# Decay exponents of the mixer rounds: from matrix products on TensorE to a running sum, subtractions and a sign mask on VectorE and GpSimd

## The chip, the cores and the metric

The kernel runs on one core of one Trainium2 chip. The metric is the device time of one execution, in microseconds (us). Three runs of the kernel before gave a median of 1232.65 us (1231.58 to 1233.64).

The engines are named as in the profile: PE is TensorE (PEld its weight loads), DVE is VectorE, ACT is ScalarE, POOL is GpSimd, SP is SyncE, which here only starts transfers. Each engine runs its own instructions in order, and waits on semaphores for the others.

## The reference, cut to what matters

One layer: a conditioned RMSNorm, a combined projection, two linear recurrences (retention and HGRN2, 4 heads each), an output projection, and a mixture of experts. The change is in the HGRN2 recurrence. Per chunk it needs the running sum `b` of `log f` over the frames, and exponentials of differences of it:

```python
def hgrn2_chunk(S, q, k, v, logf):
    L = q.shape[1]
    b = jnp.cumsum(logf, axis=1)
    inter = jnp.einsum('blhk,bhkv->blhv', q * jnp.exp(b), S)
    causal = jnp.tril(jnp.ones((L, L), dtype=bool))
    diff = b[:, :, None] - b[:, None, :]
    dec = jnp.exp(jnp.where(causal[None, :, :, None, None], diff, -jnp.inf))
    A = jnp.einsum('blhk,bmhk,blmhk->bhlm', q, k, dec)
    intra = jnp.einsum('bhlm,bmhv->blhv', A, v)
    bl = b[:, -1]
    k_dec = k * jnp.exp(bl[:, None] - b)
    S_new = jnp.exp(bl)[..., None] * S + jnp.einsum('blhk,blhv->bhkv', k_dec, v)
    return S_new, intra + inter
```

There are 1024 prompt frames and 32 sample frames, 4 heads, 128 channels per head.

## The kernel before, in words

The program has five phases, one after another: conditioning, mixers, output projection with routing, experts, combination. The mixers phase is four **rounds**, one for each pair of heads (a retention head and an HGRN2 head), over the same instructions.

A round has two parts. In the first, PE projects four blocks of columns for all 1056 frames (`turned_piece`, 12 pieces of 24 matmuls), while ACT and DVE split the next weights into a high and a low part and make `log_f`, `hk`, `hq` and the gates. In the second, nine **tiles** go through a software pipeline: tile 0 is the 32 sample frames, tiles 1 to 8 are 128 prompt frames each. Every engine's order is written out by hand as a loop `for i in range(NT + 2)`, NT = 9, and each name below is a function on one engine; at step i:

- PE: `exponents(i)`, the first half of `project(i)` (q, k, v of the tile; 24 matmuls of 512 columns in all), `scores(i-1)`, `turn_out(i-2)`, `retention_scores(i-1)`, the second half of `project(i)` with `turn_log(i+1)` ahead of its last three matmuls, `mix(i-1)`. At steps 2 and 5 also `condition` (64 small matmuls).
- ACT: `squares_of(i-2)`, `decays(i)`, `normalise(i-2)`, `copies(i-1)`, `wide_levels(i-1)`, `log_high(i+1)`, `values(i)`, `decayed_keys(i)`, a transfer of a finished tile.
- DVE: `state(i-2)`, `scored(i-1)`, `gated(i-2)`, `queries(i)`, `keys(i)`, `log_low(i+1)`, `rotary(i)`.
- POOL: `refine(i-2)`, four operations on two elements per partition.

The exponents of a tile are made in four steps. PE transposes the tile of `log_f` (`turn_log`, L934); ACT copies it as a high part (`log_high`, L732); DVE makes the low part (`log_low`, L1106); PE multiplies both by a constant table `steps` of nine 128x128 matrices of zeros and ones (`exponents`, L952 and L953), so that every column of the result is one sum of `log f` over a stretch of frames: the sum up to a frame, the sum from it to the tile's end, and for seven levels (64, 32, ... 1) the sum between a frame and the reference frame of its block. The result lies in PSUM, in ps_lv, ps_d and the projection bank that is free just then. ACT takes the exponential (`decays`, L739, L740, L743) into `decay`, and DVE multiplies it into the queries and keys (`queries` L1114 to L1118, `keys` L1129), which `scores` multiplies with one another.

Since the exponents occupy ps_lv and a projection bank, `scores(i)` also waits until `decays(i+1)` has read them (`exp_done`). The table comes from HBM at the phase's start, through the memory of `decay` (L609), and DVE rounds it (L1086).

## Time and profile before

| what | value |
|---|---|
| median of three runs | 1232.65 us |
| span of the profiled execution (first to last instruction) | 1229.3 us |
| PE busy over the span | 1092.9 us (89%) |
| DVE, ACT, POOL busy | 708.3, 601.9, 106.0 us |
| mixer rounds, from the first busy piece to the last tile | about 68 to 635 us of the span |
| distance between two rounds (starts of `decays(0)`, 250.82 and 392.52 us) | 141.7 us |

The profiled execution's time is known by its span; the median of the runs is 3.35 us above it. Busy time of PE is that of its records, in which neighbours overlap: a matmul of 512 columns is recorded with about 395 ns, and the next starts about 221 to 235 ns later. So the distance between starts tells what PE's work costs, not the mean duration. An engine's idle time is shown in square brackets behind a row, with what ended it.

### The profile page before, as it was taken

How to read it: one execution, taken by the hardware profiler on the slowest of the kernel's cores; microseconds unless marked ns; L12 is line 12 of the kernel's file. 1: busy time of each engine (PE TensorE's matmuls, PEld its weight loads, DVE VectorE, ACT ScalarE, POOL GpSimd, SP SyncE). 2: the span in 40 equal slices, each digit the busy share in tenths (PEclk: the TensorE clock that was granted, in tenths of full speed). 3: DMA queues.
4: the chain of work that ended last, by engine and by line, in shares of the span. 5: the costliest groups of instructions: out<-in, count | busy, mean ns of one | idle time of the engine just before them, and what ended most of it. 6: DMA issues, size and time to landing. Idle time of an engine off the chain costs nothing. (4 is left out here: it accounts for less than half of the span.)

```text
span 1229.3 us, 26353 instructions
## 1 busy us (share of the span) xinstructions
PE 1092.9 (89%) x8820; PEld 896.2 (73%) x8821; DVE 708.3 (58%) x1321; ACT 601.9 (49%) x1226; POOL 106.0 (9%) x237
## 2 busy tenths in 40 slices
PE   4689999999999999999949999549999998999936
PEld 4588788977898778977837878337887776778722
DVE  4623555245632565326645675777996774767538
ACT  5534445334553444534453222156886674767433
POOL 0000000000000000000000011120011001100150
PEclk9799999999999999999969999659999999999968
DMA  8532222141221321223227341469999996989465
GB/s 334 200 92 74 80 83 60 36 140 53 68 70 55 97 79 35 65 74 118 82 64 218 103 155 60 139 201 337 392 393 359 310 332 218 367 314 353 187 245 206
DMA packets 202399, 210.53 MB, mean 171 GB/s; under 512 B 15612, under 2 KB 169076, under 8 KB 202036
## 3 DMA queue, kind: packets, MB, share of 16 engines
q1 hardware_dynamic: 183120, 177.25, 43.3%
q0 software_dynamic: 5712, 18.23, 4.1%
q10 hardware_dynamic: 13492, 13.96, 3.2%
q8 instruction: 58, 0.95, 0.3%
q14 instruction: 17, 0.14, 0.0%
HBM read 185.32 MB, written 24.08 MB: 170 GB/s over the span
## 5 line engine op out<-in xcount | busy, mean ns | idle before, releaser
L2007 DVE TENSOR_TENSOR experts_w_lo<-all_raw_more,experts_w_hi 128x2048 fp32r<-128x2048 f32 x48 | 108.3, 2287 | 7.2 <-ACT experts_w_hi L1888 7.2
L2007 DVE TENSOR_TENSOR experts_w_lo<-all_raw,experts_w_hi 128x2048 fp32r<-128x2048 f32 x48 | 109.5, 2284 | 4.9 <-ACT experts_w_hi L1888 4.9
L910 PE MATMUL early_ps_proj<-mixers_w_hi,early_h_hi 128*128 128x512 f32 x256 | 106.4, 416 | 2.5 <-ACT mixers_decay L743 2.5
L2175 PE MATMUL experts_ps_g<-experts_w_hi,experts_x_hi 128*128 128x512 f32 x256 | 104.8, 409 | 2.3 <-DVE experts_x_lo L2013 2.3
L912 PE MATMUL early_ps_proj<-mixers_w_hi,early_h_lo 128*128 128x512 f32 x256 | 101.3, 396 | 0.0
L2177 PE MATMUL experts_ps_g<-experts_w_hi,experts_x_lo 128*128 128x512 f32 x256 | 101.1, 395 | 0.0
L2176 PE MATMUL experts_ps_g<-experts_w_lo,experts_x_hi 128*128 128x512 f32 x256 | 100.9, 394 | 0.0
L911 PE MATMUL early_ps_proj<-mixers_w_lo,early_h_hi 128*128 128x512 f32 x256 | 100.7, 394 | 0.0
L1184 DVE TENSOR_TENSOR mixers_qd_t<-mixers_turned,early_tables 128x128 f32<-128x128 f32 (+1 forms) x36 | 10.1, 281 | 152.6 <-ACT mixers_turned L791 135.3
L1888 ACT ACTIVATE experts_w_hi<-all_raw 128x2048 fp32r<-128x2048 f32 x48 | 91.5, 1910 | 3.0 <-DMA all_raw<-in_W_up_e_dram 2.1
L1888 ACT ACTIVATE experts_w_hi<-all_raw_more 128x2048 fp32r<-128x2048 f32 x48 | 91.6, 1912 | 1.3 <-DMA all_raw_more<-in_W_up_e_dram 0.7
L1082 DVE TENSOR_TENSOR mixers_w_lo<-all_raw,mixers_w_hi 128x1024 fp32r<-128x1024 f32 x24 | 28.6, 1221 | 74.3 <-ACT mixers_w_hi L693 74.3
L2175 PEld LDWEIGHTS experts_ps_g<-experts_w_hi,experts_x_hi 128*128 128x128 f32 x256 | 48.8, 190 | 14.8 <-issue 4.7
L910 PEld LDWEIGHTS early_ps_proj<-mixers_w_hi,early_h_hi 128*128 128x128 f32 x256 | 48.3, 189 | 14.1 <-issue 3.2
L1513 PE MATMUL output_ps_o<-output_w_lo,output_o_hi 128*128 128x512 f32 (+1 forms) x144 | 58.0, 403 | 0.0
L1512 PE MATMUL output_ps_o<-output_w_hi_in_more,output_o_hi 128*128 128x512 f32 (+1 forms) x108 | 45.7, 423 | 12.5 <-DVE output_o_lo L1543 12.5
L2177 PEld LDWEIGHTS experts_ps_g<-experts_w_hi,experts_x_lo 128*128 128x128 f32 x256 | 48.6, 190 | 10.8
L912 PEld LDWEIGHTS early_ps_proj<-mixers_w_hi,early_h_lo 128*128 128x128 f32 x256 | 48.1, 188 | 11.2
L2176 PEld LDWEIGHTS experts_ps_g<-experts_w_lo,experts_x_hi 128*128 128x128 f32 x256 | 48.8, 191 | 9.1
L911 PEld LDWEIGHTS early_ps_proj<-mixers_w_lo,early_h_hi 128*128 128x128 f32 x256 | 48.5, 190 | 8.6
L2194 PE MATMUL experts_ps_y<-experts_w_hi,experts_h_hi 128*128 128x512 f32 x128 | 52.4, 409 | 0.4 <-DVE experts_h_lo L2041 0.4
L673 POOL TENSOR_TENSOR mixers_norm<-mixers_norm 128x2 f32<-128x2 f32 (+1 forms) x36 | 6.9, 192 | 523.1 <-ACT mixers_mean_sq L774 523.1
(365 smaller groups left out, 2816.9 us busy)
## 6 DMA issues: line engine op xcount, KB each, us to landing
all_raw_more<-in_W_down_e_dram SPq DMA_DIRECT2D x128, 256.0 KB, 6.0
all_raw<-in_W_gate_e_dram SPq DMA_DIRECT2D x96, 256.0 KB, 4.8
all_raw<-in_W_up_e_dram SPq DMA_DIRECT2D x96, 256.0 KB, 5.9
all_raw<-in_W_in_dram SPq DMA_DIRECT2D x32, 512.0 KB, 4.6
all_raw<-in_W_ada_dram SPq DMA_DIRECT2D x32, 512.0 KB, 5.0
condition_w_ada_in<-in_W_ada_dram SPq DMA_DIRECT2D x4, 2048.0 KB, 11.9
all_raw_more<-in_W_gate_e_dram SPq DMA_DIRECT2D x32, 256.0 KB, 7.4
all_raw_more<-in_W_up_e_dram SPq DMA_DIRECT2D x32, 256.0 KB, 7.6
```

The costliest lines, as they stand in the source:

```text
L910: pe.matmul(out, xhi, whi, start=(k == 0), stop=False)
L911: pe.matmul(out, xhi, wlo, start=False, stop=False)
L912: last = pe.matmul(out, xlo, whi, start=False, stop=(k == KD - 1))
L1082: dve.tensor_tensor(low_of(u), raw[:, u % 4], f32(high_of(u)), ALU.subtract).then_inc(lo_done, 1)
L1512: pe.matmul(out, hi, w_hi[k][:, at], start=(k == 0), stop=False)
L1513: pe.matmul(out, hi, w_lo[:, k, at], start=False, stop=False)
L1888: act.activation(w_hi[:, 2 * p:2 * p + 2], raw_pair[p], ACT.Copy).then_inc(hi_done, 1)
L2007: dve.tensor_tensor(w_lo[:, 2 * p:2 * p + 2], raw_pair[p], f32(w_hi[:, 2 * p:2 * p + 2]), ALU.subtract).then_inc(lo_done, 1)
L2175: pe.matmul(out, x_hi[:, k, :], w_hi[:, c, at], start=(k == 0), stop=False)
L2176: pe.matmul(out, x_hi[:, k, :], w_lo[:, c, at], start=False, stop=False)
L2177: ins = pe.matmul(out, x_lo[:, k, :], w_hi[:, c, at], start=False, stop=(k == KD - 1))
L2194: pe.matmul(ps_y[:, m_, :], h_hi[:, f, :], w_hi[:, 8 + f, at], start=(f == 0), stop=False)
```

## The change

The table `steps`, its transfer and its rounding go, and with them `turn_log`, `log_high`, `log_low` and `exponents`. In their place DVE makes a running sum of `log f` over the tile in one scan (`run`), POOL makes the eight differences (`spans`: one against the tile's last frame, seven against the reference frames of the levels), DVE clears the sign bit of the seven (`sizes`), and ACT takes exp(-x) of all eight in one instruction, and exp of the running sum itself (`decays`). For the 32-frame tile POOL makes six differences. `scores` no longer waits for `exp_done`. `run_f` and `span` have one buffer each: `run(i+1)` and `spans(i+1)` wait for `decays(i)`.

```diff
-        steps = sb("steps", [P, 9, P], F32R)
-        lf_hi = sb("lf_hi", [P, P], F32R)
-        lf_lo = sb("lf_lo", [P, P], F32R)
+        run_f = sb("run_f", [P, P])
+        span = sb("span", [P, 8, P])
...
@@ sync
-            sp.dma_start(decay.rearrange("p c l -> p (c l)"), a["consts"][:, N_KEPT + N_TABLES:])\
-              .then_inc(fetched, 16)
...
@@ gpsimd
+                def spans(i):
+
+                    w = frames(i)
+                    pool.wait_ge(sum_done, n[9] + (i + 1))
+                    pool.wait_ge(exp_done, n[9] + i)
+                    b = run_f[:, 0:w]
+                    pool.tensor_tensor(span[:, 0, 0:w], b, b[:, w - 1:w].broadcast_to([P, w]), ALU.subtract)
+                    for c, h in enumerate(LEVELS, 1):
+                        if 2 * h > w:
+                            continue
+                        pairs = b.rearrange("p (b l) -> p b l", l=2 * h)
+                        last = pool.tensor_tensor(span[:, c, 0:w].rearrange("p (b l) -> p b l", l=2 * h), pairs,
+                                                  pairs[:, :, h - 1:h].broadcast_to([P, w // (2 * h), 2 * h]), ALU.subtract)
+                    last.then_inc(level_done, 1)
+
+                spans(0)
                 for i in range(NT + 2):
                     if i >= 2:
                         refine(i - 2)
+                    if i + 1 < NT:
+                        spans(i + 1)
@@ scalar
-                def log_high(i):
-
-                    w = frames(i)
-                    act.wait_ge(lft_done, n[9] + (i + 1))
-                    act.wait_ge(d_done, n[9] + i)
-                    act.activation(lf_hi[0:w, :], ps_tr[0:w, 3, :], ACT.Copy).then_inc(lfh_done, 1)
-
                 def decays(i):
                     w = frames(i)
                     act.wait_ge(d_done, n[9] + (i + 1))
                     act.wait_ge(kl_done, n[9] + i)
                     act.wait_ge(ql_done, n[9] + i)
-                    act.activation(decay[:, 8, 0:w], ps_cum[:, 0:w], ACT.Exp)
-                    act.activation(decay[:, 4:8, 0:w], ps_d[:, :, 0:w], ACT.Exp)
-                    front = ps_p[(i + 1) % 2].rearrange("p (c l) -> p c l", l=P)
-                    for lo, hi in [(0, 4)] if w == P else [(0, 1), (3, 4)]:
-                        last = act.activation(decay[:, lo:hi, 0:w], front[:, lo:hi, 0:w], ACT.Exp)
+                    act.activation(decay[:, 8, 0:w], run_f[:, 0:w], ACT.Exp)
+                    for lo, hi in [(0, 8)] if w == P else [(0, 1), (3, 8)]:
+                        last = act.activation(decay[:, lo:hi, 0:w], span[:, lo:hi, 0:w], ACT.Exp, scale=-1.0)
                     last.then_inc(exp_done, 1)
...
@@ tensor
-                    parts = [(ps_cum[:, 0:w], steps[0:w, 8, 0:w]), (ps_d[:, :, 0:w], steps[0:w, 4:8, 0:w])]
-                    parts += [(front[:, lo:hi, 0:w], steps[0:w, lo:hi, 0:w])
-                              for lo, hi in ([(0, 4)] if w == P else [(0, 1), (3, 4)])]
-                    for out, table in parts:
-                        pe.matmul(out, lf_hi[0:w, :], table, start=True, stop=False)
-                        last = pe.matmul(out, lf_lo[0:w, :], table, start=False, stop=True)
-                    last.then_inc(d_done, 1)
...
                     pe.wait_ge(ql_done, n[9] + (i + 1))
-                    pe.wait_ge(exp_done, n[9] + min(i + 2, NT))
                     pe.wait_ge(ah_done, n[9] + i)
...
@@ vector
-            dve.wait_ge(fetched, 16)
-            dve.tensor_copy(steps[:, :, :], decay[:, :, :]).then_inc(cleared, 1)
+            dve.wait_ge(cleared, 1)
...
+                def run(i):
+
+                    w = frames(i)
+                    if i == 0:
+                        dve.wait_ge(logf_done, n[1] + 1)
+                    dve.wait_ge(exp_done, n[9] + i)
+                    dve.tensor_tensor_scan(run_f[:, 0:w], s.const("ones", 0, w), log_f[:, at(i):at(i) + w], 0.0,
+                                           ALU.mult, ALU.add).then_inc(sum_done, 1)
+
+                def sizes(i):
+
+                    w = frames(i)
+                    dve.wait_ge(level_done, n[9] + (i + 1))
+                    lo = 1 if w == P else 3
+                    size = span[:, lo:8, 0:w].bitcast(I32)
+                    dve.tensor_scalar(size, size, 0x7FFFFFFF, None, ALU.bitwise_and).then_inc(d_done, 1)
...
                 for u in range(2, 8):
                     split(u, n[8])
-                log_low(0)
+                run(0)
+                sizes(0)
...
                     if i + 1 < NT:
-                        log_low(i + 1)
+                        run(i + 1)
                     if 0 < i < NT:
                         rotary(i)
+                    if i + 1 < NT:
+                        sizes(i + 1)
                     if i == NT - 2:
                         split_next(0)
```

How the order moves. On DVE, in a middle tile, the rows of before from the keys to the state of the tile before the last (names behind L are tiles; in brackets what a row waits for):

```order
L1129 TENSOR_TENSOR mixers_k_lv<-mixers_decay,mixers_hk 128x1024
L1105 REGISTER_ALU
L1106 TENSOR_TENSOR mixers_lf_lo<-mixers_ps_tr,mixers_lf_hi 128x128 [waits mixers_lfh_done]
L1213 TENSOR_TENSOR mixers_qk_cos<-mixers_qkv,early_tables 128x256 [waits mixers_rot_done,mixers_v_done]
L1213 TENSOR_TENSOR mixers_qk_sin<-mixers_qkv,early_tables 128x256
L1219 TENSOR_TENSOR mixers_rot<-mixers_qk_cos,mixers_qk_sin 128x2x64 [waits mixers_kdec_done,mixers_roped]
L1220 TENSOR_TENSOR mixers_rot<-mixers_qk_cos,mixers_qk_sin 128x2x64
L1153 ISA [waits mixers_s_done,mixers_o_done]
L1153 SCALAR_TENSOR_TENSOR mixers_s_prompt<-mixers_s_prompt,early_tables,mixers_ps_s 128x128
```

The same place of the changed kernel (the scan is listed as SCALAR_TENSOR_TENSOR into run_f):

```order
L1098 TENSOR_TENSOR mixers_k_lv<-mixers_decay,mixers_hk 128x1024
L1067 SCALAR_TENSOR_TENSOR mixers_run_f<-all_consts_sb,mixers_log_f 128x128 [waits mixers_exp_done]
L1183 TENSOR_TENSOR mixers_qk_cos<-mixers_qkv,early_tables 128x256 [waits mixers_rot_done,mixers_v_done]
L1183 TENSOR_TENSOR mixers_qk_sin<-mixers_qkv,early_tables 128x256
L1189 TENSOR_TENSOR mixers_rot<-mixers_qk_cos,mixers_qk_sin 128x2x64 [waits mixers_kdec_done,mixers_roped]
L1190 TENSOR_TENSOR mixers_rot<-mixers_qk_cos,mixers_qk_sin 128x2x64
L1073 REGISTER_ALU
L1076 TENSOR_SCALAR mixers_span<-mixers_span 128x896 [waits mixers_level_done]
L1123 ISA [waits mixers_s_done,mixers_o_done]
L1123 SCALAR_TENSOR_TENSOR mixers_s_prompt<-mixers_s_prompt,early_tables,mixers_ps_s 128x128
```

DVE's low part has become the scan, and behind the rotary there is a new instruction that waits for POOL, with the state and everything later queued behind it.

On POOL, in a middle tile, the rows of before from one refinement of the norm to the next:

```order
L673 TENSOR_TENSOR mixers_norm<-mixers_norm 128x2 [waits mixers_seed_done]
L674 REGISTER_ALU
L675 TENSOR_TENSOR mixers_norm<-mixers_norm,mixers_mean_sq 128x2 [waits mixers_norm_step]
L676 REGISTER_ALU
L678 TENSOR_SCALAR mixers_norm<-mixers_norm 128x2 [waits mixers_norm_step]
L679 REGISTER_ALU
L680 TENSOR_TENSOR mixers_norm<-mixers_norm 128x2 [waits mixers_norm_step]
L672 REGISTER_ALU
L673 TENSOR_TENSOR mixers_norm<-mixers_norm 128x2 [waits mixers_seed_done]
```

The same place of the changed kernel, from the last step of a refinement on:

```order
L674 TENSOR_TENSOR mixers_norm<-mixers_norm 128x2 [waits mixers_norm_step]
L679 REGISTER_ALU
L682 TENSOR_TENSOR mixers_span<-mixers_run_f 128x128 [waits mixers_exp_done,mixers_sum_done]
L687 TENSOR_TENSOR mixers_span<-mixers_run_f 128x128 x7
L667 TENSOR_TENSOR mixers_norm<-mixers_norm 128x2 [waits mixers_seed_done]
L668 REGISTER_ALU
L669 TENSOR_TENSOR mixers_norm<-mixers_norm,mixers_mean_sq 128x2 [waits mixers_norm_step]
L670 REGISTER_ALU
L672 TENSOR_SCALAR mixers_norm<-mixers_norm 128x2 [waits mixers_norm_step]
```

Eight operations on 128 elements per partition stand between two refinements, where none stood.

## Rows read from the trace of the kernel before

**Rows 1.** The page: busy time of the engines over the span.

```profile
PE 1092.9 (89%) x8820; PEld 896.2 (73%) x8821; DVE 708.3 (58%) x1321; ACT 601.9 (49%) x1226; POOL 106.0 (9%) x237
```

**Rows 2.** Timeline of ACT (start us, us, engine line op): starts of `decays`.

```profile
250.82 0.20 ACT L739 ACTIVATE mixers_decay<-mixers_ps_lv 128x32 f32<-128x32 f32 x1
255.72 0.28 ACT L739 ACTIVATE mixers_decay<-mixers_ps_lv 128x128 f32<-128x128 f32 x1 [3.11 <-PE early_ps_proj L953]
264.31 0.25 ACT L739 ACTIVATE mixers_decay<-mixers_ps_lv 128x128 f32<-128x128 f32 x1
...
288.82 0.26 ACT L739 ACTIVATE mixers_decay<-mixers_ps_lv 128x128 f32<-128x128 f32 x1
...
299.02 0.26 ACT L739 ACTIVATE mixers_decay<-mixers_ps_lv 128x128 f32<-128x128 f32 x1
...
332.17 0.26 ACT L739 ACTIVATE mixers_decay<-mixers_ps_lv 128x128 f32<-128x128 f32 x1
...
392.52 0.20 ACT L739 ACTIVATE mixers_decay<-mixers_ps_lv 128x32 f32<-128x32 f32 x1
```

**Rows 3.** Timeline of DVE, a middle tile.

```profile
291.20 0.29 DVE L1184 TENSOR_TENSOR mixers_qd_t<-mixers_turned,early_tables 128x128 f32<-128x128 f32 x1 [4.75 <-ACT mixers_turned L791]
...
295.65 0.28 DVE L1106 TENSOR_TENSOR mixers_lf_lo<-mixers_ps_tr,mixers_lf_hi 128x128 fp32r<-128x128 f32 x1
...
296.85 0.28 DVE L1220 TENSOR_TENSOR mixers_rot<-mixers_qk_cos,mixers_qk_sin 128x128 f32<-128x128 f32 x1
```

**Rows 4.** Timeline of ACT, the same tile.

```profile
297.17 0.40 ACT L823 ACTIVATE mixers_k_dec<-mixers_rot,mixers_kd_col 128x128 f32<-128x128 f32 x1 [1.94 <-DVE mixers_rot L1220]
297.30 0.39 ACTq L862 DMA_DIRECT2D o_scratch<-mixers_o_out  x1
297.74 0.28 ACT L765 ACTIVATE mixers_squares<-mixers_ps_o 128x128 f32<-128x128 f32 x1 [0.16 <-issue]
```

**Rows 5.** Timeline of PE, the same tile.

```profile
290.15 0.25 PE L973 MATMUL mixers_ps_lv<-mixers_q_lv,mixers_k_lv 128*32 128x64 f32 x2 [0.84 <-issue]
...
295.99 0.33 PE L952 MATMUL mixers_ps_lv<-mixers_steps,mixers_lf_hi 128*128 128x128 f32 x1
...
297.24 0.40 PE L910 MATMUL early_ps_proj<-mixers_w_hi,early_h_hi 128*128 128x512 f32 x1
```

**Rows 6.** Timeline of DVE, the first two tiles of a round.

```profile
252.76 0.27 DVE L1106 TENSOR_TENSOR mixers_lf_lo<-mixers_ps_tr,mixers_lf_hi 128x128 fp32r<-128x128 f32 x1
...
260.95 0.27 DVE L1106 TENSOR_TENSOR mixers_lf_lo<-mixers_ps_tr,mixers_lf_hi 128x128 fp32r<-128x128 f32 x1
```

**Rows 7.** Groups of POOL by form (busy us, mean ns | idle before).

```profile
L675 POOL TENSOR_TENSOR mixers_norm<-mixers_norm,mixers_mean_sq 128x2 f32<-128x2 f32 x32 | 6.2, 195 | 2.5
...
L1406 POOL MEMSET output_no_token<- 128x480 int32 x1 | 0.5, 497 | 4.6 <-POOLq L467 4.6
L661 POOL MEMSET mixers_a_hg<- 128x256 f32 x1 | 0.3, 312 | 69.7 <-issue 69.7
```

**Rows 8.** Timeline of POOL, two steps of a refinement.

```profile
289.00 0.19 POOL L673 TENSOR_TENSOR mixers_norm<-mixers_norm 128x2 f32<-128x2 f32 x1 [10.08 <-ACT mixers_mean_sq L774]
289.27 0.19 POOL L675 TENSOR_TENSOR mixers_norm<-mixers_norm,mixers_mean_sq 128x2 f32<-128x2 f32 x1
```

**Rows 9.** Groups of DVE and ACT by form.

```profile
L1136 DVE TENSOR_SCALAR mixers_hk<-mixers_hk,early_bound 128x1056 f32<-128x1056 f32 x4 | 3.1, 764 | 0.0
L1129 DVE TENSOR_TENSOR mixers_k_lv<-mixers_decay,mixers_hk 128x1024 f32<-128x1024 f32 x32 | 39.0, 1217 | 0.0
...
L1725 DVE TENSOR_TENSOR_SCAN output_first<-all_consts_sb,output_n_of 128x16 f32<-128x16 f32 x1 | 0.3, 256 | 0.0
...
L757 ACT ACTIVATE mixers_log_f<-mixers_log_f 128x1056 f32<-128x1056 f32 x4 | 4.3, 1085 | 0.0
```

**Rows 10.** Stretches: PE, PEld, DVE, ACT, POOL busy, granted clock, DMA.

```profile
29.13:32.54 3.41, 1.47 (x11) 1.06 (x10) 2.26 (x5) 2.41 (x5) 0.00 (x0) 0.97 1.06 412
32.54:35.96 3.42, 1.77 (x8) 1.37 (x7) 0.34 (x1) 0.44 (x1) 0.00 (x0) 0.50 1.05 378
```

More of the change, by code:

```diff
@@ L73 @@
               k_decay=2 * HEADS, s_decay=2 * HEADS)
-LATE = dict(steps=(len(LEVELS) + 2) * P)
-CONSTS = {**KEPT, **TABLES, **LATE}
+CONSTS = {**KEPT, **TABLES}
 N_KEPT, N_TABLES = sum(KEPT.values()), sum(TABLES.values())
-AT = {name: at for part in (KEPT, TABLES, LATE) for name, at in zip(part, np.cumsum([0, *part.values()]).tolist())}
+AT = {name: at for part in (KEPT, TABLES) for name, at in zip(part, np.cumsum([0, *part.values()]).tolist())}
 def width(i):
@@ L109, in constants @@
     c["own_block"] = m // 32 == l // 32
-    between = lambda ref: ((m > ref) & (m <= l)) | ((m > l) & (m <= ref))
-    c["steps"] = np.stack([m > l, *(between(l // (2 * h) * (2 * h) + h - 1) for h in LEVELS), m <= l], 1)
     c["iota"] = np.broadcast_to(np.arange(NE), (P, NE))
@@ L651, in _ @@
             late_stores(R - 1)
-            sp.wait_ge(fetched, 16 * 7)
+            sp.wait_ge(fetched, 16 * 6)
         @block.gpsimd
@@ L904, in project @@
                     for k in range(4 * half, 4 * half + 4):
-                        if k == 7 and i + 1 < NT:
-                            turn_log(i + 1)
                         xhi, xlo = s.h_hi[:, k, at(i):at(i) + w], s.h_lo[:, k, at(i):at(i) + w]
@@ L925, in project_sample @@
                     last.then_inc(proj_done, 1)
-                def turn_log(i):
-                    w = frames(i)
-                    if i == 0:
-                        pe.wait_ge(logf_done, n[1] + 1)
-                    pe.wait_ge(lfl_done, n[9] + i)
-                    pe.wait_ge(ar_done, n[9] + max(i - 1, 0))
-                    pe.transpose(ps_tr[0:w, 3, :], log_f[:, at(i):at(i) + w], ident).then_inc(lft_done, 1)
-                def exponents(i):
-                    w = frames(i)
-                    pe.wait_ge(lfl_done, n[9] + (i + 1))
-                    pe.wait_ge(exp_done, n[9] + i)
-                    pe.wait_ge(v_done, n[9] + i)
-                    pe.wait_ge(masked_done, n[9] + max(i - 1, 0))
-                    pe.wait_ge(ahc_done, n[8] + max(i - 2, 0))
-                    if i == 0:
-                        pe.wait_ge(t_read, n[12] + 12)
-                        pe.wait_ge(cleared, 2)
-                    front = ps_p[(i + 1) % 2].rearrange("p (c l) -> p c l", l=P)
-                    parts = [(ps_cum[:, 0:w], steps[0:w, 8, 0:w]), (ps_d[:, :, 0:w], steps[0:w, 4:8, 0:w])]
-                    parts += [(front[:, lo:hi, 0:w], steps[0:w, lo:hi, 0:w])
-                              for lo, hi in ([(0, 4)] if w == P else [(0, 1), (3, 4)])]
-                    for out, table in parts:
-                        pe.matmul(out, lf_hi[0:w, :], table, start=True, stop=False)
-                        last = pe.matmul(out, lf_lo[0:w, :], table, start=False, stop=True)
-                    last.then_inc(d_done, 1)
                 def scores(i):
@@ L1051, in _ @@
                         project_sample()
-                    if i == 0 or 1 < i < NT:
-                        exponents(i)
-                    if i == 0:
-                        turn_log(1)
-                    elif i < NT:
+                    if 0 < i < NT:
                         project(i, 0)
-                    if i == 1:
-                        exponents(1)
                     if i in (2, 5):
```

21 lines of the change are left out of this document (6 added, 15 removed).

## The prediction, made before the changed kernel ran

> **What bounds the kernel now.** I read the page first. PE is busy 89% of the span [rows 1], so it seems that work taken from PE is time gained. The reader should not stop there, for the busy share is a mean, and the change touches only the tile part of the four mixer rounds. So I went on to the timelines of one middle tile, engine by engine.
>
> ACT's timeline shows when `decays` starts in each tile of a round: 250.82, 255.72, 264.31, and so on to 332.17 us for the ninth, and 392.52 for the first of the next round [rows 2]. The plainest step, 288.82 to 299.02, takes 10.20 us. Following the waits through it gives a closed ring. `decays` starts at 288.82; ACT goes on to `normalise` and `copies`, and DVE starts `scored` at 291.20, which ended 4.75 us of idling for that copy: 2.38 us. DVE works without a gap to the low part at 295.65 (4.45 us) and to the end of `rotary` at 296.85 + 0.28 = 297.13 (1.48 us) [rows 3]. ACT takes `decayed_keys` up at 297.17, where it had waited 1.94 us for it, issues a transfer, starts the squares at 297.74 and the next `decays` at 299.02 (1.89 us) [rows 2, 4]. 2.38 + 4.45 + 1.48 + 1.89 = 10.20, with nothing left over. PE is not in this ring. It waits for it: `scores` stands 0.84 us before 290.15, a wait for `decays` [rows 5]. What PE itself needs in such a tile is 10.20 - 0.84 = 9.36 us.
>
> Other steps of the round are longer (two carry `condition` on PE, one two more transfers on ACT, one a weight split). From the third tile to the ninth the round takes 332.17 - 264.31 = 67.86 us, 11.31 a step [rows 2].
>
> **What the change removes.** On PE, six matmuls of `exponents`, 295.99 to 297.24 = 1.25 us a tile [rows 5], one transpose (I take 0.11, half the spacing of a pair of small ones, and it decides nothing), and the 0.84 us wait. PE's need falls to about 8.0 us a tile. This lies beside the ring, not in it, so it is worth nothing while the ring is the longer one. In the ring, DVE loses the low part, 0.20 us. ACT loses the high part, which stood in an idle stretch. The table's transfer and rounding at the phase's start (once) lie beside PE's first pieces: I cost them at nothing, at most a us.
>
> **What it puts in.** The next tile's `decays` now waits for a chain that starts where the low part stood, at 295.65, behind `keys`. Its parts:
> - The scan of 128 elements. A scan of 16 took 0.256 us [rows 9]; with 112 elements more at the rate of the 1024-element product (1.217 us, 1.2 ns an element at most) it is 0.39; the low part of 128 took 0.28 [rows 3]. I take 0.35, between 0.28 and 0.55.
> - Hand-overs between engines: rotary to `decayed_keys` took 0.04 us [rows 3, 4]. I take 0.10, 0.10 and 0.04 for the three.
> - P, the eight differences on POOL.
> - The mask over 896 elements. The 1056-element scalar operation took 0.764 [rows 9]; scaled, 0.65 to 0.68. I take 0.68. If it ran at the rate of the two-input product (1217 ns for 1024) it would be 1.07, and the sum below 0.39 x 32 = 12 us more.
>
> So P + 0.35 + 0.10 + 0.10 + 0.68 + 0.04 = P + 1.27. `rotary`, `decayed_keys` and the squares run beside P. `decays` itself changes little: one instruction of 1024 elements, 1.06 us by the 1085 ns of 1056 [rows 9], in place of two of 512. The ring becomes 2.38 + 4.45 + 1.27 + P = 8.10 + P. Against the plain tile it breaks even at P = 2.1; against the round's mean step of 11.31 at P = 3.2, because with a longer ring the extra work of `condition` and of the split hides under it.
>
> **P.** The page has no operation of POOL on two large inputs. A two-element one takes 0.195 us [rows 7], and two in a row, with a wait between, start 0.27 us apart [rows 8]. Filling memory costs POOL (497 - 312)/(480 - 256) = 0.83 ns an element [rows 7]. If a difference of 128 cost only that for all three streams together, it would take 0.195 + 0.105 = 0.30 us; if each of its two reads and its write cost as much, and the 0.08 us between neighbours stayed, 0.195 + 0.08 + 0.32 = 0.60. Eight make 2.4 to 4.8 us. No row is nearer to one end, so I take the middle: 0.45 each, P = 3.6 alone.
>
> POOL then runs while DVE does the four products and sums of `rotary`, some 1.28 us of the 1.48 after 295.65 [rows 3]. Whether the two slow each other no row shows, as POOL's few operations are too small. The bounds are 0 and 1.28 us on P; I take 0.6, about half. So P = 4.2 where `rotary` runs beside it, and 3.6 for tile 1 (call it P0), which has none.
>
> The Trainium skill (GPSIMD Engine Reference, 3.1 Elementwise) gives 2.6 cycles an element for a two-input operation at 1.2 GHz. An estimate from that page for 126 elements more than the two of rows 7 is 0.27 + 0.195 = 0.47 us, by which the sum below would be 4 to 5 us higher.
>
> **The sum, per round.** Head: `decays(1)` started at 255.72; now it starts at 252.76 [rows 6] + 1.27 + P0 = 254.03 + P0, a shift of P0 - 1.69. From it to the end of `keys(1)` are 260.95 - 255.72 = 5.23 us [rows 2, 6], so the next step is 6.50 + P where it was 8.59: P - 2.09. Six more steps: 6 x (8.10 + P) - 67.86 = 6P - 19.26. Together P0 + 7P - 23.04, which is 3.6 + 29.4 - 23.0 = +10.0 us a round and +39.8 us in four (the four rounds repeat at 141.7 us). Tile 0's six small differences are made under PE's last piece. After the ninth `decays` the tail has the same work on PE, and I count it as equal.
>
> The sum is made on the profiled span: 1229.3 + 39.8 = 1269.1, and with the 3.35 us between that span and the median of the runs, 1272.5 us. The steady step should be 12.3 us, of which PE works 8.0 and stands 4.3.
>
> **Rivals.**
> - *POOL and DVE exclude each other.* P is 3.6 + 1.28 = 4.88: 4 x (3.6 + 34.2 - 23.0) = +59 us, 1291.5 us. Against it: it is the full bound of a cost that nothing here has shown. The Trainium skill (SBUF, Who interferes with whom) states just this, that a VectorE instruction with two SBUF inputs and a GpSimd instruction that reads SBUF block one another for a whole instruction; `rotary` consists of such. No row of this trace shows it.
> - *POOL slow as well.* 0.60 us each and the full 1.28: P0 = 4.8, P = 6.1, 4 x (4.8 + 42.6 - 23.0) = +97 us, 1330 us. For it, the reference frames are read as repeated elements in blocks down to two.
> - *The other side: POOL keeps up.* 0.30 us each, no interference: P = 2.4, 4 x (19.2 - 23.0) = -15 us, 1217 us. PE's 8.0 us stay under the ring of 10.5, so it can't gain more by this way. It decides at 0.36 us an operation: below it the kernel is faster. For it speaks the 0.83 ns; against it, that this is the lower bound of both unknowns.
> - *Even.* 0.36 us each, or a little more with a shorter ring elsewhere: 1232 us.
> - *PE's clock falls.* PE will stand 4.3 us in every tile. In the conditioning phase, after the stretch from 29.13 to 32.54 us, in which PE was busy 1.47 us, the granted clock went from 0.97 to 0.50, that is from 2.4 to 1.2 GHz [rows 10]. If PE ran a whole tile at 1.2 GHz, its 8.0 us would be up to 16.0, longer than the ring by 3.7; over 24 steps +89 on top of the forecast, 1361 us. Against it: PE's slower work first fills its own idle time, and then it no longer stands.
>
> That the change doesn't do what it says I set aside: the order shows the matmuls gone and the new operations in place.
>
> **How the numbers follow.** The forecast, 1272.5 us, gets 0.50, with a range of its own of 1250 to 1290 us. Full exclusion 0.20, slow POOL 0.10, the clock 0.04, the gain 0.11, even 0.05. About 0.2% (2.5 us) is what a measurement of this kernel can tell from no change; so slower 0.84, same 0.05, faster 0.11. The range that should hold the time 8 times in 10 is 1240 to 1320 us: its low end is reached with 0.38 us an operation and no interference (4 x (24.3 - 23.0) = +5, 1238 us), its high end takes in full exclusion with 0.53 us an operation; it leaves out the gain and most of the two dearest cases.
>
> **What would show it.** On POOL's timeline, eight differences in 3.6 us for tile 1 and about 4.2 later, their starts 0.45 apart, wider while DVE is in `rotary`. On DVE, a wait before the mask for POOL, about 3 us in each middle tile. On ACT, starts of `decays` 12.3 us apart, all waiting for the mask, none for PE. On PE, no stop before the first score matmul, but one before `turn_out`, and less busy time in the rounds at the same clock. The forecast is wrong if a difference takes under 0.36 us or over 0.6, if `decays` is held by the squares (then `rotary` or `mix` is the late one), or if PE is the one without gaps.

## The result, and the profile after

| | before | after |
|---|---|---|
| median of four runs of each | 1232.9 us | 1272.34 us (1270.16 to 1275.88) |
| ratio, 95% interval | | 1.0316 (1.0291 to 1.0341) |
| span of the profiled execution | 1229.3 us | 1273.7 us |
| mean granted clock of TensorE | 0.946 | 0.916 |

The forecast was 1272.5 us, 0.2 us beside the median. That hit was luck: two of its terms were wrong by more than 20 us each, in opposite directions. How the runs showed this is the subject of what follows.

The page of the kernel after, its engines, and two of the 40-slice rows:

```profile
PE 1073.9 (84%) x8560; PEld 881.8 (69%) x8561; DVE 743.2 (58%) x1356; ACT 593.9 (47%) x1154; POOL 224.8 (18%) x517
...
PE   4688888988889887988875999719999998999946
...
PEclk8798999988999899998996998858999999999968
```

Beside [rows 1], PE lost 19.0 us of busy time, POOL gained 118.8, DVE 34.9. The last row is the one to stop at. The mixer rounds are the slices of 31.8 us from the fourth to the twenty-first, and in six of them the digit of the granted clock is an 8 (0.80 to 0.90; a 9 is 0.90 or more). The same row of the kernel before has a 9 in each slice from the third to the twentieth, and its tiles from 534.20 to 615.10 us ran at 1.00 throughout:

```profile
PEclk9799999999999999999969999659999999999968
```

One middle tile of the kernel after, DVE, POOL and ACT in order of time (start us, us, engine line op, idle before it in brackets). It answers [rows 2 to 4]:

```profile
608.58 0.29 ACT L745 ACTIVATE mixers_decay<-mixers_run_f 128x128 f32<-128x128 f32 x1
610.95 0.29 DVE L1154 TENSOR_TENSOR mixers_qd_t<-mixers_turned,early_tables 128x128 f32<-128x128 f32 x1 [3.12 <-ACT mixers_turned L794]
615.42 0.42 DVE L1067 TENSOR_TENSOR_SCAN mixers_run_f<-all_consts_sb,mixers_log_f 128x128 f32<-128x128 f32 x1
615.75 0.40 DVE L1183 TENSOR_TENSOR mixers_qk_cos<-mixers_qkv,early_tables 128x256 f32<-128x256 f32 x1
615.91 0.83 POOL L682 TENSOR_TENSOR mixers_span<-mixers_run_f 128x128 f32<-128x128 f32 x1 [6.03 <-DVE mixers_run_f L1067]
616.71 2.67 POOL L687 TENSOR_TENSOR mixers_span<-mixers_run_f 128x128 f32<-128x128 f32 x7
616.82 0.48 DVE L1190 TENSOR_TENSOR mixers_rot<-mixers_qk_cos,mixers_qk_sin 128x128 f32<-128x128 f32 x1
617.34 0.40 ACT L826 ACTIVATE mixers_k_dec<-mixers_rot,mixers_kd_col 128x128 f32<-128x128 f32 x1 [2.45 <-DVE mixers_rot L1190]
619.00 0.28 ACT L777 ACTIVATE mixers_mean_sq<-mixers_mean_sq,all_eps 128x2 f32<-128x2 f32 x1
619.41 0.63 DVE L1076 TENSOR_SCALAR mixers_span<-mixers_span 128x896 int32<-128x896 int32 x1 [2.11 <-POOL mixers_span L687]
620.07 0.31 ACT L745 ACTIVATE mixers_decay<-mixers_run_f 128x128 f32<-128x128 f32 x1 [0.79 <-DVE mixers_span L1076]
```

The ring is the predicted one. From `decays` to `scored` 2.37 us; to the scan 4.47; the scan and a hand-over 0.49; the eight differences from 615.91 to 619.38, 3.47; mask and hand-overs 0.69; in all 11.49 us. ACT had finished its squares at 619.28 and stood 0.79 us for the mask. So GpSimd is what this tile waits for. Not every tile shows it. Over the whole trace the waits of `decays` for the mask are (us, times)

```profile
  DVE mixers_span L1076: 26.2, 16
```

16 of 36; four of the others belong to the 32-frame tile, and in the remaining 16, as at 608.58 above, ACT comes straight from its squares. The ninth run takes this up.

The same eight differences at the head of a round, where no rotary product runs beside them:

```profile
114.22 0.40 POOL L682 TENSOR_TENSOR mixers_span<-mixers_run_f 128x128 f32<-128x128 f32 x1 [10.41 <-DVE mixers_run_f L1067]
114.58 2.57 POOL L687 TENSOR_TENSOR mixers_span<-mixers_run_f 128x128 f32<-128x128 f32 x7
117.18 0.63 DVE L1076 TENSOR_SCALAR mixers_span<-mixers_span 128x896 int32<-128x896 int32 x1 [3.04 <-POOL mixers_span L687]
119.54 0.32 PE L960 MATMUL mixers_ps_tr<-mixers_turned 128*32 128x32 f32 x2 [4.46 <-ACT mixers_turned L797]
```

114.22 to 117.15 is 2.93 us, 0.366 us a difference. The last row shows where PE's wait went: in this step it stands 4.46 us, for ACT's copy behind the first full tile's `decays`. What follows it is a clock of one half. Stretches of PE in the kernel after (PE busy, granted clock, DMA share, GB/s):

```profile
569.54:572.96 3.42, 0.00 (x0) 0.79 1.03 303
572.96:576.38 3.42, 2.39 (x7) 0.50 0.49 148
576.38:579.80 3.42, 3.42 (x13) 0.71 0.00 0
579.80:583.22 3.42, 3.42 (x18) 1.00 0.00 0
...
593.48:596.90 3.42, 1.83 (x63) 1.00 1.00 366
596.90:600.32 3.42, 2.27 (x9) 0.78 0.04 11
600.32:603.74 3.42, 3.42 (x16) 0.72 0.00 0
```

A clock of 0.50 is 1.2 GHz. Four such falls stand in the last round, at 569.54, 596.90, 631.10 and 655.04 us, each in or behind a slice in which PE was idle for a good part (two other such slices, at 607.16 with 1.15 us of PE's work in it and at 641.36 with 2.08, had none). What a fall does to PE's work is seen in the first round, in the starts of neighbouring matmuls of 512 columns:

```profile
121.24 0.63 PE L908 MATMUL early_ps_proj<-mixers_w_hi,early_h_hi 128*128 128x512 f32 x1
121.66 0.63 PE L909 MATMUL early_ps_proj<-mixers_w_lo,early_h_hi 128*128 128x512 f32 x1
```

0.42 us apart, and the twelve from 119.79 to 124.86 us take 5.07 us.

Now the prediction's own sum, with what the trace shows for its two unknowns: P0 = 2.93, P = 3.47. Per round 2.93 + 7 x 3.47 - 23.04 = +4.2 us, in four +16.7. Measured are +39.4 between the medians. Some 23 us come from elsewhere, and the starts of `decays` say where. A step is from one start to the next, a round its eight steps, the tail from the ninth start to the first of the next round; us:

| | steps of the last round | rounds, all four | three tails | start of `decays(0)` |
|---|---|---|---|---|
| before | 4.90, 8.59, 13.30, 11.20, 10.20, 12.11, 10.18, 10.37 | 325.1 | 181.1 | 108.95 |
| after | 6.16, 10.91, 12.95, 12.44, 11.49, 11.50, 11.21, 11.32 | 355.2 | 187.2 | 111.68 |

The 44.4 us between the two spans are 30.1 in the rounds, 6.1 in the tails, 2.7 ahead of them and 5.4 behind the last. The profiled execution after was itself the slowest of its four, 3.5 us over the median.

### The profile page after: what moved, and what is told of

The parts are those of the page before. It is cut to its first block and busy times, and to the rows that moved or that the text cites. A ratio compares the mean times of both kernels' runs of the same rounds, so it can differ in the third digit from the quotient of the medians.

```text
span 1273.7 us, 25938 instructions
## 1 busy us (share of the span) xinstructions
PE 1073.9 (84%) x8560; PEld 881.8 (69%) x8561; DVE 743.2 (58%) x1356; ACT 593.9 (47%) x1154; POOL 224.8 (18%) x517
## 5 line engine op out<-in xcount | busy, mean ns | idle before, releaser
L908 PE MATMUL early_ps_proj<-mixers_w_hi,early_h_hi 128*128 128x512 f32 x256 | 118.0, 461 | 0.0
L909 PE MATMUL early_ps_proj<-mixers_w_lo,early_h_hi 128*128 128x512 f32 x256 | 111.4, 435 | 0.0
L910 PE MATMUL early_ps_proj<-mixers_w_hi,early_h_lo 128*128 128x512 f32 x256 | 110.6, 432 | 0.0
L687 POOL TENSOR_TENSOR mixers_span<-mixers_run_f 128x128 f32<-128x128 f32 (+1 forms) x244 | 93.4, 416 | 0.0
L682 POOL TENSOR_TENSOR mixers_span<-mixers_run_f 128x128 f32<-128x128 f32 (+1 forms) x36 | 20.2, 562 | 342.9 <-DVE mixers_run_f L1067 342.9
L1804 POOL COPY experts_index<-experts_lists 128x1 int32 (+2 forms) x25 | 18.0, 718 | 278.7 <-PE experts_ps_x L2048 188.5
L1004 PE MATMUL mixers_ps_ot<-all_consts_sb,mixers_normed 128*128 128x128 f32 (+1 forms) x72 | 15.9, 306 | 59.2 <-ACT mixers_normed L785 59.2
L910 PEld LDWEIGHTS early_ps_proj<-mixers_w_hi,early_h_lo 128*128 128x128 f32 x256 | 54.6, 213 | 13.8
L908 PEld LDWEIGHTS early_ps_proj<-mixers_w_hi,early_h_hi 128*128 128x128 f32 x256 | 55.3, 216 | 12.5 <-issue 1.6
L909 PEld LDWEIGHTS early_ps_proj<-mixers_w_lo,early_h_hi 128*128 128x128 f32 x256 | 54.9, 214 | 10.6
```

The source lines that it names most:

```text
L687: last = pool.tensor_tensor(span[:, c, 0:w].rearrange("p (b l) -> p b l", l=2 * h), pairs, pairs[:, :, h - 1:h].broadcast_to([P, w // (2 * ...
L908: pe.matmul(out, xhi, whi, start=(k == 0), stop=False)
L909: pe.matmul(out, xhi, wlo, start=False, stop=False)
L910: last = pe.matmul(out, xlo, whi, start=False, stop=(k == KD - 1))
```

## The experiments

Each kernel was timed beside the kernel before, on one chip with the others of its group. The unchanged numbers were 1232.4 to 1234.8 us in the four groups. Two theories: *the ring* (the tile waits for GpSimd, and nothing else matters) and *the ring and the clock* (PE's new idle stretches also bring down its clock, and PE's slowed work then sets some steps).

**1. GpSimd's work twice.**

```diff
-                    pool.tensor_tensor(span[:, 0, 0:w], b, ...)
+                    for out in (spare, span):
+                        pool.tensor_tensor(out[:, 0, 0:w], b, ...)
...
```

> The kernel after, in which GpSimd makes the differences of each tile twice, first into a spare buffer that nobody reads, then into the one that is read. Ring theory (a tile waits for its own differences, all of GpSimd's time stands in the ring): each round grows by one more set at the first tile (2.93 us) and seven at the others (3.47 us each), 27.2 us, times 4 rounds 109 us: 1381 us, 1365 to 1400. Ring and clock together (the emptier TensorE is granted less clock in the rounds, and its own work then joins what is late): 5 to 30 us on top, 1385 to 1410, and the granted clock of the span falls below the 0.92 of the kernel after. Cover theory (part of GpSimd's time hides beside work that would be late anyway, so the differences cost less than their length): under 1360 us.

Measured: 1346.41 us (1345.46 to 1348.78), ratio 1.0919 (1.0897 to 1.094). That is 74 us over the kernel after, in the range of the cover theory and below those of the other two. The group of added differences:

```profile
L689 POOL TENSOR_TENSOR mixers_spare<-mixers_run_f 128x128 f32<-128x128 f32 x224 | 91.4, 442 | 0.0
```

The steps of the last round are 9.03, 12.64, 14.13, 14.97, 14.28, 14.36, 14.09, 14.15 us. Against the kernel after the first grew by 2.87 us, the whole of a set, and the seventh by 2.88, but the second by 1.7 and the third by 1.2. Over all four rounds the steps grew by 74.7 us where 109 were expected. Nearly half of the miss is a wrong length: the second set no longer runs beside `rotary`, so it takes 2.93 us (709.63 to 712.57) and not 3.47; that is 4 x 7 x 0.54 = 15 us. The other 19 lie in steps that were already late for something other than GpSimd (half of the full tiles of the kernel after show no wait for the mask), so that its extra time hid there. This is the first sign against the ring alone.

**2. PE kept busy.** The added matmuls write a bank that nobody reads.

```diff
+                    if i == 1:
+                        pe.wait_ge(t_read, n[12] + 12)
+                        fill(16)
+                    elif 2 < i < NT and i != 5:
+                        fill(8)
```

> The kernel after, with matmuls on TensorE whose results nobody reads, in its wait between the scores of a tile and the transposes of the tile before: 16 of 512 columns at the second tile, 8 at five of the later ones. At full clock 8 take about 1.7 us, where TensorE waits 2.4. Clock theory (part of the 40 us is TensorE's lower granted clock in the rounds, because it waits there now): the granted clock within the rounds comes back toward 1.00, the head of a round loses some 2.5 us and the two slow steps behind it some 2.7, about 5 us a round, 1252 us, 1245 to 1262. Ring theory alone (the clock costs nothing, since GpSimd and VectorE set the step): no change or some us slower, 1270 to 1280.

Measured: 1250.69 us (1249.73 to 1253.3), ratio 1.0144 (1.0123 to 1.0165), 21.6 us less than the kernel after, though PE does 224 matmuls more:

```profile
L1001 PE MATMUL early_ps_d<-mixers_w_hi,early_h_hi 128*128 128x512 f32 x224 | 57.9, 403 | 0.0
```

Its stretches behind the same point of the last round (columns as above):

```profile
552.52:555.94 3.42, 3.42 (x16) 1.00 1.03 298
555.94:559.36 3.42, 2.78 (x14) 1.00 0.54 160
559.36:562.78 3.42, 3.42 (x19) 1.00 0.00 0
```

and its matmuls in the second tile of the first round:

```profile
119.40 0.40 PE L910 MATMUL early_ps_proj<-mixers_w_hi,early_h_lo 128*128 128x512 f32 x1
119.63 0.40 PE L908 MATMUL early_ps_proj<-mixers_w_hi,early_h_hi 128*128 128x512 f32 x1
```

0.23 us apart; the same twelve, from 118.83 to 121.83, take 3.00 us. The clock is 1.00 from the head of the round to its end. The steps are 6.15, 9.81, 12.16, 11.42, 11.48, 11.50, 11.29, 11.29 us. The plain ones, from the fifth on, are those of the kernel after to 0.1 us; the second, third and fourth are 1.1, 0.8 and 1.0 us shorter, and the tails 60.9 to 61.1 instead of 62.4. All four rounds are alike to 0.03 us (85.10 to 85.13), where those of the kernel after differ by 2 us. The rounds sum to 340.5 us, 15.4 over before, where the prediction's sum with the measured P gave 16.7; the three tails are 1.8 us over before. So of the 17.3 us that are left over the kernel before, some 15 are the ring's, with GpSimd's true time. The clock cost 21.6 us: against the kernel after, the rounds of the two traces are 14.7 us shorter and three tails 4.3.

**5 and 6. The two halves of the filling.**

```diff
 # fifth run: the lines "elif 2 < i < NT and i != 5: fill(8)" left out
 # sixth run: the lines "if i == 1: ... fill(16)" left out
```

> The kernel after with the unread matmuls at the second tile alone (16 of 512 columns, once in a round, where TensorE waits 4.5 us for the first full tile's decays). The run with all of them came out 21.6 us under the kernel after. Theory of separate falls (each idle stretch of TensorE brings one fall of the clock, which costs in the steps right behind it): only the third step gets shorter, 10.9 to 9.8 us, and perhaps the fourth, so 4 to 9 us in all: 1266 us, 1262 to 1270, and the falls behind the fourth tile and at the end of a round stay. Theory of one cause (the emptiness at the head brings down what follows in the round): all of it, 1251 us, 1249 to 1255.

> The complement: the unread matmuls at tiles 3, 4, 6, 7 and 8 and none at the head. Theory of separate falls: the fall at the head stays (third step 10.9 us), the fifth step goes from 12.4 to 11.4 us and the stretch behind a round's last decays from 62.4 to 61.0 us: 10 to 17 us less than the kernel after, 1257 us, 1254 to 1263; with the run that has the head alone, the two savings add up to the 21.6 us of both, within 3 us. Theory of one cause at the head: 1268 to 1274 us.

Measured: 1262.54 us (1260.0 to 1264.02), ratio 1.0237 (1.0211 to 1.0263), and 1261.79 us (1260.21 to 1263.81), ratio 1.0238 (1.0211 to 1.0265): 9.8 and 10.5 us less than the kernel after, 20.3 together against 21.6 for both. The falls at the head and those of the later tiles are separate. (The expectations count the steps one higher: their third is the second here, their fifth the fourth.) With the head filled, the second step is 9.8 us in all rounds, and the fourth is still slow (12.1 to 13.5); with the steps filled, the second stays at 10.7 to 11.2, the fourth is 11.4 in three rounds and the tails 60.9 to 61.0. Both lie in the ranges of the theory of separate falls, the head's at its low end: the head's fall costs in the third step too (about 13.0 us with it, 12.1 without), which the expectation had only as a perhaps. The theory of one cause at the head is out.

**7. The differences on VectorE.**

```diff
+                    dve.wait_ge(sum_done, n[9] + (i + 1))
+                    b = run_f[:, 0:w]
+                    dve.tensor_tensor(span[:, 0, 0:w], b, b[:, w - 1:w].broadcast_to([P, w]), ALU.subtract)
...
-                    if i + 1 < NT:
-                        spans(i + 1)
```

> The kernel after with the eight differences on VectorE, right behind the running sum, and none on GpSimd. VectorE makes a tensor-tensor operation of 128 elements in about 0.25 to 0.29 us, so a set takes some 2.1 us. They then stand one behind the other with the rotary products (2.0 us) which in the kernel after ran beside GpSimd. Ring theory: 2.1+2.0 us, less the 0.5 us that VectorE and GpSimd cost each other, against 3.47 us: the plain step goes from 11.5 to 11.6 to 12.1 us, the first step of a round gets 0.8 us shorter: 1278 us, 1265 to 1292. Rival (GpSimd is what costs, VectorE would have had the room): under 1260 us.

Measured: 1282.2 us (1279.89 to 1286.63), ratio 1.0409 (1.0375 to 1.0444). A piece of DVE's timeline, where the differences and `rotary` now stand in a line:

```profile
633.61 0.43 DVE L1049 TENSOR_TENSOR_SCAN mixers_run_f<-all_consts_sb,mixers_log_f 128x128 f32<-128x128 f32 x1
634.07 0.29 DVE L1053 TENSOR_TENSOR mixers_span<-mixers_run_f 128x128 f32<-128x128 f32 x1
634.27 1.50 DVE L1058 TENSOR_TENSOR mixers_span<-mixers_run_f 128x128 f32<-128x128 f32 x7
635.68 0.42 DVE L1175 TENSOR_TENSOR mixers_qk_cos<-mixers_qkv,early_tables 128x256 f32<-128x256 f32 x1
...
636.69 0.28 DVE L1182 TENSOR_TENSOR mixers_rot<-mixers_qk_cos,mixers_qk_sin 128x128 f32<-128x128 f32 x1
636.89 0.62 DVE L1068 TENSOR_SCALAR mixers_span<-mixers_span 128x896 int32<-128x896 int32 x1
```

VectorE makes eight in 1.61 us (634.07 to 635.68), 0.20 each against GpSimd's 0.36 to 0.37, and its last rotary operation takes 0.28 us where it took 0.48 beside GpSimd. Yet the plain step is 12.07 to 12.28 us. The one that ends at 638.86 us reads: `decays` to `scored` 2.37, to the scan 4.66, to the end of `rotary` at 636.97 3.36, and from there the 1.89 us of keys and squares that closed the ring of before. The differences now stand ahead of `rotary`, so they push all that hangs on it; on GpSimd they ran beside it. My range held, but by another chain than the one I wrote, which had the signs as the last release. The faster engine gives the slower kernel: what an operation stands ahead of counts for more than how long it takes.

**8 and 9. The keys behind the decays**, in the kernel before and in the kernel after. The same edit of ScalarE's order in both:

```diff
-                    if i < NT:
-                        decayed_keys(i)
...
+                    if 1 <= i <= NT:
+                        decayed_keys(i - 1)
                     if i >= 2:
                         normalise(i - 2)
```

> The kernel before with one edit of order on ScalarE: the decayed keys of tile i-1 are made behind the decays of tile i. It takes out of the ring of before the 1.9 us in which ScalarE makes the keys and the squares behind the rotary products. TensorE's own work with the exponents, 9.36 us a tile, then bounds: the plain step goes from 10.2 to about 9.4 us, 7 steps and 4 rounds: 22 us less than before, 1211 us, 1200 to 1222. Rival (TensorE reads the decayed keys late and the wait moves there): 1228 to 1236. If it comes out near 1182 us, the gain of the fourth experiment is the order of ScalarE alone and owes nothing to the exponents that left TensorE.

> The kernel after with ScalarE's decayed keys moved behind the next decays, as in the eighth experiment. Ring theory: in the kernel after, GpSimd's differences end later than ScalarE's keys and squares, so the signs and not the keys release the decays. The move opens a part that no longer bounds: 1268 us, 1262 to 1275. Rival (the keys are still in the ring, and the 13 us that the move gave the kernel before come here too, since 20 of 36 decays show no wait for the signs): 1255 to 1262.

Measured: before with it, 1219.63 us (1217.81 to 1222.66), ratio 0.9891 (0.9865 to 0.9916); after with it, 1270.29 us (1267.38 to 1272.87), ratio 1.0292 (1.0258 to 1.0326), the same as the kernel after within what can be told. In the kernel before, `decayed_keys` is in the ring, and 13 us come out with it; in the kernel after GpSimd ends later than the keys and the squares, and the same edit does nothing. With it the waits of `decays` for the mask are

```profile
  DVE mixers_span L1076: 84.3, 28
```

28 of 36 instead of 16, and the kernel is no faster for it: single steps move (the third takes 13.7 us for 13.0, the fourth 11.5 for 12.4), but the plain step stays at 11.6 us. The gain before was 9 us short of the value I gave, though in its range: the plain step is 9.63 us, not 9.4, the step of 12.12 us did not move at all, and the tails grew from 60.4 to 61.7 us. The fourth experiment below, at 1182 us, is still 37 us under this version of before, so its gain is not ScalarE's order alone.

**3, 4, 11 and 12. GpSimd out of the ring.** The sum and the differences get two buffers, and VectorE makes the sum of tile i+1 before it takes up the scores of tile i-1, so that GpSimd works beside those.

```diff
-        span = sb("span", [P, 8, P])
+        span = sb("span", [P, 2, 8, P])
...
+                    if i + 1 < NT:
+                        run(i + 1)
                     if 1 <= i <= NT:
                         scored(i - 1)
...
-                    if i + 1 < NT:
-                        run(i + 1)
                     if 0 < i < NT:
                         rotary(i)
                     if i + 1 < NT:
                         sizes(i + 1)
```

The third run is this; the eleventh puts `sizes` ahead of `rotary`; the twelfth has the keys behind the decays; the fourth has both.

> The kernel after, with the running sum and the differences double-buffered: VectorE makes the sum of tile i+1 ahead of the mask of the scores of tile i-1, GpSimd its differences beside that, and the signs come last on VectorE, behind the rotary products. GpSimd's 3.47 us leave the ring. Ring theory: the step goes from 11.5 us to what the rest takes, about 10 to 10.3 us (2.4 us of copies and normalisation, 4.5 us of scores, low part and accumulation, the rest of VectorE's rotary work, signs 0.63, scan 0.42), 7 steps and 4 rounds: 34 to 42 us less, 1235 us, 1220 to 1245, which is about the kernel before. Clock theory: with the shorter steps TensorE is granted more clock again and the heads shorten too, 10 us more, 1225 us. Rival (GpSimd beside VectorE costs VectorE what the order gains): 1255 to 1272.

> As the kernel with early differences, but the signs stand ahead of the rotary products on VectorE, and ScalarE makes the decayed keys of tile i-1 behind the decays of tile i instead of ahead of them. So neither the rotary products nor the decayed keys lie between the masked scores and the next decays. Ring theory: the ring is then 2.4+4.5+0.6 us and hand-overs, below TensorE's own work of about 8 us a tile, so TensorE bounds the step at 8.2 to 9 us: 7 steps and 4 rounds of 2.5 to 3.3 us less than the kernel after, 70 to 92 us, 1190 us, 1175 to 1215. Rival (another release, such as the keys' decay for TensorE or the read-out of the tile before, takes the place): 1215 to 1250.

> The kernel with early differences (third experiment, 1229.0 us) with one of the fourth experiment's two edits: the signs ahead of the rotary products on VectorE; ScalarE's keys stay ahead of the decays. Ring theory: the decays still wait behind the keys, which wait for the rotary products, now 0.55 us later: 2.4+4.5+0.6+1.5+1.9 = 10.9 us a step, about what the third experiment showed (11.1): 1229 us, 1222 to 1240. Rival (the order of the signs is what the fourth experiment gained by): under 1205.

> The other edit alone: the keys behind the next decays, the signs still behind the rotary products. Ring theory: the ring is 2.4+4.5+1.5+0.6 = 9.0 us, against 8.4 to 8.8 in the fourth experiment: some 0.4 us more in each of 28 steps, 1193 us, 1185 to 1202, so the keys carry most of the 47 us between the third and the fourth experiment. Rival (the two edits gain only together, because each alone leaves the rotary products in the ring): 1215 to 1232.

| | keys ahead of the decays | keys behind them |
|---|---|---|
| signs behind `rotary` | third: 1228.99 us, 0.9955 (0.9937 to 0.9973) | twelfth: 1188.07 us, 0.9631 (0.9608 to 0.9655) |
| signs ahead of it | eleventh: 1241.91 us, 1.005 (1.0027 to 1.0072) | fourth: 1182.18 us, 0.9581 (0.9565 to 0.9598) |

Taking the 3.47 us out of the ring brings the kernel from 1272 to 1229 us, and the plain step from 11.5 to 11.1. That the step fell so little and the time so much is the heads: the first two steps are 2.69 and (in three rounds) 8.48 us instead of 6.16 and 10.91, because tile 1's differences are ready before its `decays` are due:

```profile
530.90 0.31 ACT L745 ACTIVATE mixers_decay<-mixers_run_f 128x128 f32<-128x128 f32 x1 [0.79 <-DVE mixers_span L1076]
539.38 0.29 ACT L745 ACTIVATE mixers_decay<-mixers_run_f 128x128 f32<-128x128 f32 x1
```

What holds the step then is the chain by `rotary`, the keys and the squares, as in [rows 4]. The twelfth run opens it; its ring was expected at 9.0 us, and ACT's rows show 9.05, all but one of the full tiles' `decays` in a round waiting for the signs:

```profile
531.34 0.31 ACT L745 ACTIVATE mixers_decay<-mixers_run_f 128x128 f32<-128x128 f32 x1 [0.16 <-DVE mixers_span L1076]
...
540.39 0.31 ACT L745 ACTIVATE mixers_decay<-mixers_run_f 128x128 f32<-128x128 f32 x1 [0.51 <-DVE mixers_span L1076]
```

With the signs first as well, `decays` waits for nothing on DVE from the second full tile on, the plain steps are 8.4 to 8.6 us, near the 8.0 that the prediction counted for PE, and PE has no gap in them:

```profile
527.82:536.23 8.41, 8.41 (x100) 1.00 0.06 18
```

The eleventh run, for which I gave 1229 us and a range up to 1240, came out 13 us above the third, just outside the range, and on the slow side of the kernel before. Its plain steps, 10.7 to 11.1 us in two of the rounds (up to 11.8 in the others), are the 10.9 that the ring gave, but the third run's seventh and eighth steps had been shorter than that (10.2 and 10.9 us), and these grew by 5 us in the four rounds. Another 7 stand in the second to sixth step. Between the first and the last `decays` the mean granted clock is 0.96 in the eleventh run and 0.98 in the third, so I take them for further falls of the clock; no run with PE kept busy has shown it. The profiled execution was also the slowest of the eleventh's nine, 5 us over its median.

The fourth version, 1182.18 us, is the fastest: 4.2% under the kernel before and 90 us under the kernel after.

**10. The fourth version with the head filled.**

```diff
+                    if i == 1:
+                        pe.wait_ge(t_read, n[12] + 12)
+                        fill(16)
```

> The fastest version so far (early differences, keys behind the decays, 1182.2 us) with the unread matmuls at the second tile of a round. Its third step took 10.06 us in three rounds, in which the clock had fallen, and 8.52 us in one. Theory of separate falls: three times 1.5 us, 1177.5 us, 1174 to 1180. Rival (TensorE bounds this version's steps, so the 16 added matmuls of some 3.4 us cost part of their time in each round): 1183 to 1195.

Measured: 1187.47 us (1184.69 to 1188.59), ratio 0.9607 (0.9578 to 0.9636), 5 us slower than without (3 us by the two ratios, whose intervals overlap). The value I gave, 1177.5 us, was wrong, and the rival's range of 1183 to 1195 held. PE in its first tiles:

```profile
113.64 3.92 PE L1001 MATMUL early_ps_d<-mixers_w_hi,early_h_hi 128*128 128x512 f32 x16
117.50 0.25 PE L960 MATMUL mixers_ps_tr<-mixers_turned 128*32 128x32 f32 x2
```

The copy that PE waited for was there at 114.98 us; the added matmuls held the transposes until 117.50. The second step is 10.97 us in all rounds, worse than the 10.06 of a fallen clock. PE is the engine that bounds there, and here the filling took more time than PE had idle.

## Why the prediction was right, and where it was not

- **What bounds the tile**: right for the plain tiles. The ring of before, the place of the chain put into it, and 8.10 + P held: 11.49 us measured, 8.10 + 3.47 = 11.57 by the sum. The sign that every `decays` would wait for the mask did not hold: 16 of the 32 full tiles show it, and in the rest the squares ended last, the case that the prediction named as one of its signs of being wrong. The ninth run, with the squares out of the way, is no faster. The head's two shifts held as well, once the clock is held up: P0 - 1.69 gives a first step of 6.14 us, measured 6.16; 6.50 + P gives a second of 9.97, measured 9.81 in the second run. Six more steps at 11.57 are 69.4, measured 69.1 there.
- **Scan, mask, exponential**: 0.42 us for 0.35, 0.63 for 0.68, 1.04 for 1.06. The first two nearly cancel, and the exponential stands beside the chain. The three hand-overs took 0.13 us for 0.24.
- **P, the eight differences: the term that was too large.** 0.45 us each was the middle of 0.30 and 0.60; it is 0.366. P0 3.6 became 2.93, P 4.2 became 3.47: 0.67 + 7 x 0.73 = 5.8 us a round, 23.1 us in all. The estimate of 0.47 us from the rate in the Trainium skill (GPSIMD Engine Reference, 3.1 Elementwise) lies above the trace too; the measurement decides.
- **GpSimd beside VectorE**: 0.6 was taken, 0.54 measured (3.47 - 2.93). GpSimd's first difference took 0.83 us for 0.40, VectorE's last rotary operation 0.48 for 0.28. The Trainium skill (SBUF — State Buffer, Who interferes with whom) says that a VectorE instruction with two SBUF inputs contends with a GpSimd instruction that reads SBUF, and calls the port pair they share an exclusive lock. The trace agrees that both lose time; but in the 1.4 us in which both ran GpSimd lost 0.54 us and VectorE some 0.3, so neither stood for the whole of the other's work, which the rival at 0.20 had taken.
- **The clock: the term that was missing.** The forecast had nothing for it and left it a rival at 0.04, in one form, a whole tile at half clock in every step, +89 us. The argument against it, that PE's slower work fills its own idle time, holds in the seventh step of the last round, which has the fall at 631.10 us in it and takes 11.21 us, against 11.29 in the second run at full clock. It fails in the second to fourth step and in the tail, where PE sets the step: 21.6 us, shown by the second run. I had read [rows 10] as a case of its kind and then asked only whether every tile would be hit.
- **The tail counted as equal**: it grew by 2.0 us each; 1.4 of them are the clock's, by the second run, and 0.6 are left unexplained.
- **Even, and slower than before**: the sign was right by the ring alone (the second run is 1.4% slower at full clock), but with the true P by 17 us and not by 40. The break-even that the rival named, 0.36 us a difference, holds for P without interference; the differences took 0.366, and the interference did the rest.

So the hit is luck, the sum of -23.1 and +21.6 us. The range, 1240 to 1320, would have held the time of the second run too. Of the 39.4 us between the medians, about 17 are the ring's and 22 the clock's. Why PE's clock falls in some rounds of the third and fourth run and not in others (8.52 or 10.06 us for the same step) stays open.

## What to carry to other kernels

Work taken from a busy engine is worth nothing if it comes back as a wait in the ring: first write down the ring with its numbers, and look at where the new work stands in it; a buffer more and an earlier start brought 43 us here, and one edit of order on a third engine 41 more, while the faster engine for the same work cost 10. When a change makes TensorE wait where it did not wait before, price the clock separately, and look for the cost in the steps that TensorE's own work sets, which here were those just behind the idle time. And a forecast that comes out right is to be checked by its terms as one that does not.

## What the runs showed of the hardware that was not expected

- GpSimd's difference of 128 elements, with one operand a repeated element: 0.366 us from start to start, with blocks down to two elements no slower than the whole row. VectorE's: 0.20 us. The scan of 128 elements on VectorE: 0.42 us.
- GpSimd and VectorE beside each other: 0.54 us lost on GpSimd over 1.4 us of VectorE's rotary products, some 0.3 us on VectorE.
- An idle stretch of TensorE of 4.46 us was followed by matmuls of 512 columns 0.42 us apart instead of 0.23, twelve of them in 5.1 us instead of 3.0, at a granted clock of 0.50 (1.2 GHz), and then 1.00 again. With unread matmuls in that stretch the clock stayed at 1.00. The falls of all four rounds together cost 21.6 us.
- With the unread matmuls in place the four rounds repeat to 0.03 us; without them the same kernel's rounds differ by 2 us.
